# DeltaNet over eight heads: the scan of one head among the inverse levels of the next

### What does this kernel compute?

```python
qkv = jax.nn.silu(centred_depthwise_conv(qkv, conv_w))      # 5 taps
q = l2_normalize(q.reshape(shp)) * (B_HEAD_DIM ** -0.5)
k = l2_normalize(k.reshape(shp))
...
a_mat = jnp.where(strict, jnp.einsum('bhnid,bhnjd->bhnij', kb, kc) * decay, 0.0)
sol = lax.linalg.triangular_solve(a_mat, rhs, left_side=True, lower=True, unit_diagonal=True)
u, w = sol[..., :dv], sol[..., dv:]
...
def step(state, inp):
    v_new = u_i - jnp.einsum('bhcd,bhde->bhce', w_i, state)
    o_i = jnp.einsum('bhcd,bhde->bhce', qd_i, state) + jnp.einsum('bhij,bhje->bhie', qk_i, v_new)
    state = state * gl_i[..., None, None] + jnp.einsum('bhcd,bhce->bhde', kd_i, v_new)
    return state, o_i
...
o = rms_norm(o_f + o_b, norm_w) * jax.nn.silu(z.reshape(shp).astype(jnp.float32))
```

### Which lines change?

The stages of a head become small functions, and the order in which each engine calls them is new. While head h goes through its inverse, the scan pieces of head g = h - 1 are called between the levels; the sum and the norm of g come at the end of h, and its gate and its transposes in head h + 1. The z projection of head h moves from the preceding head's scan to the levels of h itself, one token tile at a time, and the projections of q, k and v are cut into halves. Head 7 has its scan behind the loop, in `last_scan`. The two directions share a bank, a semaphore and one evacuation for each level. The inverse, the query-key products, and the tokenwise keys and values have two buffers each; the arena's second part makes room for them. The per-head copies of scalars and of the convolution taps are gone.

```diff
+            def squares(h, n):
...
                 for d in (FWD, BWD):
                     for t in range(TT):
                         for rows in HALVES:
+                            last = mm(blocks_of(5, 256 * d)[rows, t, :], block(pwT, pwT_c, d, t, rows),
+                                      block(pw, pw_c, d, t, rows))
+                last.then_inc(s("pw_ps"), 1)
...
+            def head(h):
+                g = h - 1
...
+                norms(h)
+                key_products(h)
+                keys_by_token(h)
+                if h:
+                    solved(g, 0)
+                ahead_part(0, 0)
+                if h:
+                    out_and_state(g, 0)
+                ahead_part(0, 1)
+                if h:
+                    from_state(g, 1)
+                values_by_token(h)
+                first_powers(h)
+                if h:
+                    solved(g, 1)
+                ahead_part(1, 0)
+                squares(h, 1)
+                if h:
+                    out_and_state(g, 1)
+                ahead_part(1, 1)
+                if h >= 2:
+                    result_to_features(h - 2, 0)
+                grow(h, 1)
+                squares(h, 2)
+                if h:
+                    from_state(g, 2)
+                ahead_part(2, 0)
+                grow(h, 2)
+                squares(h, 3)
+                if h:
+                    solved(g, 2)
+                ahead_part(2, 1)
+                grow(h, 3)
+                squares(h, 4)
+                if h:
+                    out_and_state(g, 2)
+                proj_z(h, 0)
+                grow(h, 4)
+                squares(h, 5)
+                if h:
+                    from_state(g, 3)
+                proj_z(h, 1)
+                grow(h, 5)
+                if nxt:
+                    decays(h + 1, FWD)
+                if h:
+                    solved(g, 3)
+                proj_z(h, 2)
+                cross_inputs(h)
+                if h:
+                    out_and_state(g, 3)
+                proj_z(h, 3)
+                if nxt:
+                    decays(h + 1, BWD)
+                cross_blocks(h)
+
+            def last_scan():
+                g = BH - 1
+                for step in range(TT):
+                    if step:
+                        from_state(g, step)
+                    solved(g, step)
+                    if step == 1:
+                        result_to_features(g - 1, 5)
+                    pair_v(0, step)
+                    out_and_state(g, step)
+                scores(0)
+                scores(1)
+                result_to_features(g, 5)
```

VectorE's order in the new head, cut to the parts that stand beside the scan:

```diff
+                key_scalars(h)
+                if h:
+                    new_values(g, 0)
+                    state_and_out(g, 0)
+                key_matrices(h)
+                values_and_query_scale(h)
+                if h:
+                    residual(g, 1)
+                start_inverse(h)
+                if h:
+                    new_values(g, 1)
+                if h >= 2:
+                    gated_result(h - 2)
                 if nxt:
+                    conv(h + 1, 0)
...
+                if h:
+                    state_and_out(g, 1)
+                add_power(h, 1)
...
+                cross_in(h)
+                if h:
+                    sum_of_directions(g)
+                cross_out(h)
```

More of the change, by code:

```diff
@@ L177, in build @@
[L177 to L197, removed]
+        deltanet = Area(MIXER_FLOATS, WORK_FLOATS + 4096)
+        raw = deltanet.take(3, S + 2 * HALO)
+        cv = deltanet.take(3, S)
+        sq = deltanet.take(2, S)
+        LAST_HEAD_FREE = deltanet.at
+        qkv = [deltanet.take(3, S) for _ in range(2)]
+        sz = [deltanet.take(S) for _ in range(2)]
@@ new lines, in build @@
+        k_tok = [deltanet.take(TT, P) for _ in range(2)]
+        v_r = [deltanet.take(TT, P) for _ in range(2)]
+        qkd = [deltanet.take(2, TT, P) for _ in range(2)]
+        tT = [deltanet.take(2, TT, P) for _ in range(2)]
+        gmask = deltanet.take(2, TT, P)
+        decay = gmask
+        d_strict = deltanet.take(2, TT, P)
+        d_incl = deltanet.take(2, TT, P)
+        pw = deltanet.take(2, TT, P)
+        pwT = deltanet.take(2, TT, P)
+        pw_c = deltanet.take(2, TT, HB)
+        pwT_c = deltanet.take(2, TT, HB)
@@ L198, in build @@
+        tT_c = deltanet.take(2, TT, HB)
+        t_nat = deltanet.take(TT, HB)
+        zz = deltanet.take(TT, HB)
+        res = deltanet.take(2, P)
+        vn = deltanet.take(2, P)
+        vs = deltanet.take(2, P)
+        state = deltanet.take(2, P)
+        o_dir = deltanet.take(2, TT, P)
+        yb = deltanet.take(TT, P)
+        yb_sq = deltanet.take(TT, P)
+        c1 = sb("c1", [P, 2, 2, TT])
         nc1 = sb("nc1", [P, 2, TT])
-        c2 = sb("c2", [P, 2, TT])
-        neg_eg = sb("neg_eg", [P, 2, TT])
+        c2 = sb("c2", [P, 2, 2, TT])
@@ L217, in build @@
         sc = [work.take(S) for _ in range(2)]
[L218 to L221, removed]
+        pr = [work.take(S) for _ in range(2)]
+        qa, ka, va = [yaT[:, 1, :]], [yaT[:, 2, :]], [split(yaT[:, 3, :], (TT, P))]
+        for _ in range(2):
+            qa.append(work.take(S))
+            ka.append(work.take(S))
+            va.append(work.take(TT, P))
+        PAIR_BUFFER = (0, 1, 2, 1)
         prT = [work.take(TT, P) for _ in range(2)]
@@ L435, in load_merge @@
                               (wa_v, PAIRS, n * P), (wb_v, KD, n * P)])
[L437 to L442, removed]
+            for h in range(BH):
+                if h >= 2:
+                    sp.wait_ge(s("proj_qkv"), 3 * (h - 1))
+                load_head(h, h % 2)
+                if h >= 2:
+                    sp.wait_ge(s("proj_z"), h - 1)
+                load_z(h, h % 2)
             for p in range(PAIRS):
                 if p < 2:
-                    sp.wait_ge(s("proj_z"), BH - 1 + p)
+                    sp.wait_ge(s("proj_qkv"), 3 * (BH - 1 + p))
                 else:
@@ L560, in _ @@
             pool.memset(raw[:, :, HALO + S:], 0.0).then_inc(s("pool_setup"), 1)
-            pool.memset(tT, 0.0).then_inc(s("tT_cleared"), 1)
-            heads(pool, head)
-            pool.wait_ge(s("silu_z"), BH)
+            for b in range(2):
+                pool.memset(tT[b], 0.0).then_inc(s("tT_cleared"), 1)
+            pool.wait_ge(s("gates_dve"), 10)
+            gate_masks(0)
+            for h in range(BH):
+                masks(h)
+                if h < BH - 1:
+                    gate_masks(h + 1)
+            pool.wait_ge(s("silu_qkv"), BH)
             pool.wait_ge(s("ss_ps"), BH)
-            pool.wait_ge(s("tail"), 8 * (BH - 1))
             pool.iota(t_i, [[1, DW]], base=-(TT - 1) * P, channel_multiplier=-1).then_inc(s("pool_setup"), 1)
@@ L658, in _, with proj_qkv @@
             last.then_inc(s("setup_ps"), 1)
[L661 to L665, removed]
+            def proj_qkv(h, part, half):
+                b = h % 2
+                if half == 0:
                     if part == 0:
+                        pe.wait_ge(s(f"wcols_loaded{b}"), head_cols(h // 2))
+                    if part == 0 and h:
@@ new lines, in proj_qkv, with proj_z @@
+                for k in range(4 * half, 4 * half + 4):
+                    last = mm(bank(part % 2), wcols[b][:, part, k, :], hT[:, k, :], k == 0, k == KD - 1)
+                if half:
+                    last.then_inc(s("proj_qkv"), 1)
+            def proj_z(h, t):
+                b = h % 2
+                if t == 0:
+                    pe.wait_ge(s(f"zcols_loaded{b}"), 16 * (h // 2 + 1))
+                    if h < BH - 1:
+                        pe.wait_ge(s("raw_ready"), 3 * h + 5)
@@ L672, in proj_qkv @@
                     else:
-                        pe.wait_ge(s("raw_ready"), 3 * h + 1)
+                        pe.wait_ge(s("qkva_ready"), 2)
                 for k in range(KD):
[L675 to L685, removed]
+                    last = mm(tiles_of(1)[:, t, :], hT[:, k, t * P:(t + 1) * P], wcols[b][:, 3, k, :],
+                              k == 0, k == KD - 1)
@@ L687, in pair_k @@
+                if t == TT - 1:
+                    last.then_inc(s("proj_z"), 1)
             def pair_k(p, part, k):
@@ L778, in head, with first_powers @@
-                if nxt:
-                    proj_qkv(hn, i_n, bn, 0)
-                else:
-                    for kk in range(KD):
-                        pair_k(0, 0, kk)
+                    last = nc.tensor.transpose(tiles_of(5)[:, t, :], tile(qkv[h % 2][:, 2, :], t), ident[:, :])
+                last.then_inc(s("v_tok_ps"), 1)
+            def first_powers(h):
+                pe.wait_ge(s("pT_made"), 2 * h + 2)
+                pe.wait_ge(s("qkd_ready"), 2 * h + 2)
+                for d in (FWD, BWD):
+                    for t in range(TT):
+                        last = nc.tensor.transpose(tiles_of(6 + d)[:, t, :], pwT[:, d, t, :], ident[:, :])
+                    last.then_inc(s("pw0_ps"), 1)
```

(266 more changed lines are left out.)

514 lines of the change are left out of this document (208 added, 306 removed).

### Where does the old version spend its time?

One profiled execution on the slowest core, in us unless ns is written; L12 is line 12 of the kernel. 1 busy time (PEld: TensorE's weight loads), 2 busy tenths in 40 slices (PEclk: granted clock), 3 DMA queues, 4 the chain that ended last, 5 costly groups with the idle time before them and its releaser, 6 DMA issues.

```text
span 2386.0 us, 33268 instructions
## 1 busy us (share of the span) xinstructions
PE 2143.3 (90%) x13117; PEld 1662.5 (70%) x13117; DVE 1625.1 (68%) x1757; ACT 1166.4 (49%) x1086; POOL 180.1 (8%) x222
## 2 busy tenths in 40 slices
PE   6988988898879989986889999999999999999980
PEld 4666656665655668865668887787787787787770
DVE  2454445454564553325788988988988989888874
ACT  2332223222222342213467777777777777777761
POOL 1010011001100000000010000110110101001002
PEclk8988988898879999996999999999999999999995
DMA  4111011100111123333589999999999999999974
GB/s 109 37 36 36 3 36 36 37 19 10 28 27 27 37 57 93 97 128 132 205 322 375 380 373 373 367 380 370 373 382 371 372 375 369 378 371 362 374 274 186
DMA packets 164501, 495.98 MB, mean 208 GB/s; under 512 B 11896, under 2 KB 85752, under 8 KB 131608
## 3 DMA queue, kind: packets, MB, share of 16 engines
q1 hardware_dynamic: 152887, 452.72, 52.2%
q0 software_dynamic: 6912, 25.17, 2.8%
q10 hardware_dynamic: 4608, 16.78, 1.7%
HBM read 473.66 MB, written 20.97 MB: 207 GB/s over the span
## 4 chain that ended last, share of the span: by engine, by line
PE 43%; DVE 25%; DMA 18%; issue 7%; ACT 6%; DVEq 0%; SPq 0%; POOL 0%; POOLq 0%; ACTq 0%
PE ps L632 42%; DVE w L1845 15%; DMA arena<-in_w_gate_up_dram 11%; DMA arena<-in_w_down_dram 5%; ACT w L1363 4%; DVE xgT L1937 1%; DVE xs L2052 1%; DVE arena L1924 1%; DVE arena L1955 1%; PE ps L934 1%; DVE actT L1941 1%; DVE arena L1633 0%; DVE arena L1713 0%; DVE arena L1709 0%; DVE arena L1965 0%
## 5 line engine op out<-in xcount | busy, mean ns | idle before, releaser
L1845 DVE TENSOR_TENSOR w<-arena,w 128x2048 fp32r<-128x2048 f32 x384 | 869.0, 2284 | 132.4 <-ACT w L1363 131.3
L1363 ACT ACTIVATE w<-arena 128x2048 fp32r<-128x2048 f32 x384 | 733.7, 1916 | 333.4 <-DMA arena<-in_w_gate_up_dram 211.3
L632 PE MATMUL ps<-w,xgT 128*128 128x512 f32 x3072 | 722.9, 394 | 0.8 <-DVE w L1845 0.7
L632 PEld LDWEIGHTS ps<-w,xgT 128*128 128x128 f32 x3072 | 573.6, 189 | 138.5 <-issue 17.0
L632 PE MATMUL ps<-arena 64*64 64x64 f32 (+4 forms) x6048 | 628.8, 280 | 26.0 <-DVE arena L1644 7.7
L632 PEld LDWEIGHTS ps<-arena 64*64 64x64 f32 (+3 forms) x6048 | 435.2, 158 | 197.7 <-issue 150.1
L632 PE MATMUL ps<-w,actT 128*128 128x512 f32 x1536 | 366.4, 396 | 25.8 <-DVE w L1845 11.0
L632 PEld LDWEIGHTS ps<-w,actT 128*128 128x128 f32 x1536 | 287.8, 190 | 92.4 <-DVE w L1845 18.5
L573 POOL TENSOR_TENSOR waited<-ones 128x1 f32<-128x1 f32 x65 | 48.3, 742 | 1487.3 <-PE ps L1035 1013.3
L1629 DVE TENSOR_TENSOR arena<-arena,ps 128x256 f32<-128x256 f32 x64 | 26.9, 421 | 106.3 <-PE ps L632 106.3
L1783 DVE TENSOR_TENSOR cols_lo<-arena,cols_hi 128x1024 fp32r<-128x1024 f32 (+1 forms) x32 | 34.7, 1092 | 79.4 <-ACT cols_hi L1312 79.4
(11 more groups left out here) (275 smaller groups left out, 1964.6 us busy)
## 6 DMA issues: line engine op xcount, KB each, us to landing
arena<-in_w_gate_up_dram SPq DMA_DIRECT2D x256, 1024.0 KB, 6.9
arena<-in_w_down_dram SPq DMA_DIRECT2D x128, 1024.0 KB, 7.0
arena<-in_w_in_dram SPq DMA_DIRECT2D x60, 512.0 KB, 5.3
expert_rows<-arena ACTq DMA_DIRECT2D x32, 512.0 KB, 8.3
arena<-in_w_branch_b_dram SPq DMA_DIRECT2D x8, 512.0 KB, 6.1
arena<-in_w_out_dram SPq DMA_DIRECT2D x2, 2048.0 KB, 7.6
xs<-in_x_dram SPq DMA_DIRECT2D x4, 512.0 KB, 5.4
arena<-in_w_branch_a_dram SPq DMA_DIRECT2D x8, 256.0 KB, 5.5
```

The source lines that it names most:

```text
L632: return nc.tensor.matmul(o, lhsT, rhs, start=start, stop=stop, **kw)
L1363: A(w_hl[b][0], w_raw[b], ACT.Copy).then_inc(s(f"hi_ready{b}"), 1)
L1845: V.tensor_tensor(w_hl[b][1], w_raw[b], w_hl[b][0].bitcast(F32), ALU.subtract)\
```

### What were the times without the change?

| what | value |
|---|---|
| device time, median of 3 | 2394.05 us (2387.87 to 2407.21) |
| the profiled execution's own time | 2387.77 us |
| its span | 2386.0 us |
| TensorE matmul busy | 2143.3 us, 90% |
| VectorE busy | 1625.1 us, 68% |
| ScalarE busy | 1166.4 us, 49% |
| mean granted TensorE clock | 0.934 |

### Faster or slower?

Run time went down by 4.5%.

The kernel after takes 2287.39 us (median of four, 2282.49 to 2290.99), the kernel before 2392.22 us. The ratio is 0.955, with a 95% interval of 0.9504 to 0.9596, so the change gains about 105 us where the prediction had 88. The median lies at the low end of the range from 2285 to 2338; the ratio times 2392.22 is 2284.6 us, just under it.

A forecast was written before the change was run, and what follows sets the result against it. The prediction took TensorE to bound the part changed: 57 + 7 x 65 + 28 = 540 us against 628, 88 us less, with attention, merge and experts unchanged. It forecast 2308 us, range 2285 to 2338.

The forecast's parts named there:

- The main cause: TensorE sets the end; filling its waits with the preceding head's scan and normalisation can remove 11.3 us idle a head.
- The second half of the cause, the clock: Starving also slows TensorE's granted clock, costing another 5.3 us a head, which can go too.
- The step that failed: Heads 1 to 7, with the preceding head's scan pieces among their work, were to take 65 us each.
- 62 us of work: A head without the idle time and slow clock: 78.5 - 16.6 = 62 us.
- I allow 3 us: Allowance a head for TensorE still being held by VectorE's in-order work, giving 65 us.
- The fear behind the allowance: Scan pieces behind a convolution or query scale, or key products behind GpSimd's decay masks, still hold TensorE; 3 us allowed.
- the last scan, 28 us: The last scan stands alone with its four steps, the value projection and the tail: about 28 us.
- Head 0: The first head has no scan beside it and was to take about 57 us.
- The eight heads of before: At 78.5 us each, the kernel before's eight heads were taken as some 628 us.
- The way to the other side: Shared waits and VectorE's order cost 1.5 us in twelve pieces, 18 us a head: about 2420 us; slower by over 1%, 0.02.

### Why was the prediction right about the cause and wrong in a term of its sum?

- **The main cause.** The prediction said that TensorE sets the end and that the change fills its waits with another head's work. That is what happened: idle time of TensorE fell from 11.3 to 1.9 us a head, and a head from 78.5 us to 62.8 us (heads 1 to 6). With everything else of the change kept and only the order put back (the scan in a block behind its own head, the normalisation and transposes behind it), the kernel took 2465.0 us, 177.6 us more than the 2287.4 of the kernel after and 72.8 more than the 2392.2 of the kernel before. So the whole gain of 105 us is the order's, and it also pays for what the other parts of the change, the sharing of banks and waits among them, cost in the old order.
- **The second half of the cause, the clock.** The prediction counted 5.3 us a head of slow clock on top of 11.3 us idle. In the trace of before, 11.0 us of a head's busy time lie at half clock, which by estimate costs 5.5 us; in the kernel after it is nothing in four of the heads 1 to 6 and 1.7 us in two. The busy time of a head, with the same matmuls, fell from 67.2 to 60.8 us, and by the same estimate 4.9 of these 6.4 us are the clock. Seven useless matmuls in the longest wait of the kernel before made it 17.4 us faster although they let nothing start earlier. Where the clock stayed at 1.00 behind them a head took 74.9 us, and in two heads, where it fell to 0.56, 78.9 us. The Trainium skill, in "TensorE: Matmul & The Clock Gate", section "HAM oscillation — how this bites in real kernels", tells of a loop whose bursts of matmuls start at the low clock after each wait for data, and advises to reorder it so that TensorE stays busy. The rows here agree in the main: the clock was 0.50 behind 6.67 us of waiting, and once the waits were 0.16 to 0.78 us it was 1.00 through four of six heads, though in the two others it still fell (to 0.73 over 5 us in one).
- **The step that failed: 65 us for each of the heads 1 to 7, which is 62 us of work and "I allow 3 us" of new waits.** The seven took 62.2 us each (from 126.75 to 562.00 us), 2.8 us less. Seven times 2.8 us are 20 us, more than the whole miss in the total. Heads 1 to 6 took 62.8 us. Most of the allowance was in fact used, with 1.9 us of waits and 0.6 us of slow clock a head. What was too high is the 62 itself: the matmuls of a head needed 60.3 us at full clock, where the kernel before gives 78.5 - 11.3 - 5.5 = 61.7 us for the same ones. It is the place of the scan, with the projections between its pieces, that makes this difference, as with the whole old order put back it was 61.3 us, and with only the normalisation and transposes put back 60.1 us. That matmuls of the old scan only looked busy while they waited for one another would explain it, but no run shows it. Head 7 took 58.7 us, 5.0 of them waits. There is no next head to project for, and the value projection of the attention, which stands in its stead, comes in the last scan. The prediction counted it there and did not take it out of head 7.
- **The fear behind the allowance,** that VectorE's single order would hold TensorE, came true in two places a head: 0.78 us before scan step 1 applies the inverse, where VectorE forms the step's residual behind the key matrices and the query scale, and 0.54 us before the inputs of the cross blocks, where the last power is added behind the new values of scan step 3.
- **A term that was too small: the last scan, 28 us.** It took 595.76 - 562.00 = 33.8 us. It has no levels around it, and TensorE waits eight times in it, 12.2 us together. The longest wait is 4.19 us, where VectorE works through the attention's distance counts between two steps, and the next 3.67 us, before the transposes of the last result.
- **Terms that nearly cancel.** Head 0 was right (56.6 us, said to be 57). The eight heads of before took 630.8 us, not 628, and the first head's norms start 3.8 us earlier because its z projection left the front of the kernel. With these, 88 + 20 + 3 + 4 - 6 = 109 us, which is by how much the attention starts earlier in the trace (595.76 against 704.75 us). The forecast of 2308 us is 2 us above its own sum, as 2394 - 88 is 2306.
- **The way to the other side did not open.** The prediction named shared waits of the two directions as what could make the kernel slower, at 1.5 us in each of twelve pieces (its own terms, 57 + 7 x 80 + 28 = 645 against 628, give about 2411 us, not the 2420 that it names). In the old order with shared directions there are such waits: 88.7 us a head against 78.5, with 0.76 to 0.79 us at four places of the levels and 0.44 to 0.70 us at each turn of the scan. Of these 10.2 us, 5.6 are idle time and by estimate 5.0 slow clock. In the new order there is mostly a projection or another head's piece in front of such a wait, and the waits that TensorE sees are 1.9 us a head. How the new order would do with separate directions was not tried. That the sharing itself causes the 10 us is read from these waits and not shown, as the run also placed the key and value transposes and the z projection a little differently from the kernel before.

### What carries over to other kernels?

Where the bounding engine starves in a dependent chain, look for the next unit's independent work and cut it into pieces, each long enough to cover one round trip to the other engines; here three projections of about 7 us in halves, and the inverse levels, covered a four-step scan and its normalisation. The Trainium skill, in "Perfetto Trace Analysis", section "Optimization Strategy", suggests interleaving regimes in which different engines are the most contended. This trace agrees: while VectorE normalised in the kernel before, it was busy for 4.61 of 5 us and TensorE for none, and in the kernel after a stretch has 4.36 and 4.22 us of the two. Count such a gap twice on TensorE: as idle time, and as slow clock for the matmuls behind it. Merging two streams to save instructions can cost more than it saves unless a third fills the waits that the two used to cover for each other. Measure the merge and the new order apart: here the kernel with the merge and the small changes around it, but in the old order, was 73 us slower than before, and the new order then won 178.

### What did the runs show of the hardware that was not expected?

- Useless matmuls made the kernel faster: seven in each of seven heads gained 17.4 us.
- In two heads of that kernel the clock fell behind waits of 0.67 and 0.78 us with transposes between them (in one to 0.76 and 0.56 over ten us), and in the others of the same execution, with the same waits, it stayed at 1.00. Heads of 78.9 and 74.9 us stand side by side for that reason. In the kernel after, heads of 63.9 and 62.3 us do, the longer ones with a lower clock (0.73 over 5 us in one) behind waits of 0.54, 0.16 and 0.45 us. What decides it is open.
- In the old order with shared directions, the clock fell behind waits of 1.82 and 0.62 us, and then stood at 0.50 from 475 to 485 us, while TensorE was busy for 3.4 to 3.6 of each 5 us and its waits were 0.45 to 0.95 us.
